# Expert rows in units of 64, two units per step in the column halves of TensorE

**Profile.** The page is one execution under the profiler, slowest core; times in us unless marked ns, Lnnn a source line. Parts: engine busy times, 40 slices in busy tenths (PEclk is TensorE's granted clock), DMA queues, the critical chain, the costliest instruction groups (busy, mean ns, idle before and its releaser), DMA issues. The chain is left out here.

```text
span 4619.5 us, 62772 instructions
## 1 busy us (share of the span) xinstructions
PE 3725.0 (81%) x25816; PEld 2209.5 (48%) x25816; DVE 1465.2 (32%) x2905; ACT 745.4 (16%) x1306; POOL 668.0 (14%) x459
## 2 busy tenths in 40 slices
PE   5399985889976839999992589985895929999991
PEld 1166643788863414444441344544783514444440
DVE  0301102676766631111115421003565731111116
ACT  0000012223212201111112000113561201111102
POOL 0000003232231210000004000002242320000004
PEclk9699977999987869999996699997897959999995
DMA  9952122112116268888885421117625248888874
GB/s 400 363 217 82 60 89 97 63 36 68 39 34 202 77 231 338 328 339 337 331 322 191 137 76 59 64 54 156 155 73 180 87 159 335 333 332 337 339 291 182
DMA packets 346642, 877.17 MB, mean 190 GB/s; under 512 B 69157, under 2 KB 154165, under 8 KB 340686
## 3 DMA queue, kind: packets, MB, share of 16 engines
q1 hardware_dynamic: 293376, 675.89, 41.9%
q0 software_dynamic: 39648, 151.87, 8.2%
q10 hardware_dynamic: 13392, 46.13, 2.5%
HBM read 694.76 MB, written 183.29 MB: 190 GB/s over the span
## 5 line engine op out<-in xcount | busy, mean ns | idle before, releaser
L1885 PE MATMUL moe_ps_h<-moe_wi,moe_xT 128*128 128x512 f32 x2112 | 922.0, 595 | 18.6 <-DMA moe_wi<-in_moe_w_in_dram 18.6
L1885 PEld LDWEIGHTS moe_ps_h<-moe_wi,moe_xT 128*128 128x128 f32 x2112 | 398.7, 191 | 494.8 <-issue 494.8
L1904 PE MATMUL moe_ps_y<-moe_wo,moe_hT 128*128 128x512 f32 x1056 | 464.2, 593 | 0.0
L2349 PE MATMUL qkv_ps<-qkv_hh,qkv_wr 128*128 128x512 f32 (+1 forms) x1152 | 385.3, 492 | 22.1 <-DVE qkv_qsT L2299 19.6
L394 PE MATMUL mix_ps<-mix_mix,mix_wr 128*128 128x344 f32 x1152 | 336.0, 455 | 22.0 <-issue 22.0
L1962 DVE TENSOR_TENSOR moe_h<-moe_sg,moe_ps_h 128x512 f32<-128x512 f32 x66 | 45.4, 688 | 914.1 <-PE moe_ps_h L1885 914.1
L1904 PEld LDWEIGHTS moe_ps_y<-moe_wo,moe_hT 128*128 128x128 f32 x1056 | 195.9, 191 | 220.6 <-issue 220.6
L2349 PEld LDWEIGHTS qkv_ps<-qkv_hh,qkv_wr 128*128 128x128 f32 x1152 | 194.4, 196 | 213.2 <-issue 190.2
L394 PEld LDWEIGHTS mix_ps<-mix_mix,mix_wr 128*128 128x128 f32 x1152 | 220.7, 192 | 136.8 <-issue 24.2
L1727 PE MATMUL post_ps_mm<-post_wo,post_zt 128*128 128x512 f32 x576 | 275.5, 636 | 0.0
L1855 POOL DMA_DIRECT2D moe_X<-t_xs_d x66 | 34.8, 528 | 1394.0 <-PE moe_ps_x L1866 1377.2
(11 more groups left out here) (381 smaller groups left out, 4974.8 us busy)
## 6 DMA issues: line engine op xcount, KB each, us to landing
moe_wi<-in_moe_w_in_dram SPq DMA_DIRECT2D x66, 4096.0 KB, 16.1
moe_wo<-in_moe_w_out_dram SPq DMA_DIRECT2D x66, 2048.0 KB, 13.5
ada_w<-in_ada_w_dram SPq DMA_DIRECT2D x32, 1536.0 KB, 37.0
moe_X<-t_xs_d POOLq DMA_DIRECT2D x70, 512.0 KB
t_ysl_d<-moe_y ACTq DMA_DIRECT2D x68, 512.0 KB, 8.0
t_xs_d<-mix_z POOLq DMA_DIRECT2D x1, 25600.0 KB
t_proj_d<-mix_ev POOLq DMA_DIRECT2D x48, 516.0 KB
wkv_raw<-t_proj_d SPq DMA_DIRECT2D x40, 516.0 KB
```

Source lines behind the costliest of these rows:

```text
L1885: ins = pe.matmul(ps_h[:, half], xT[:, j, k, :], wi[:, j, k, half * DE:(half + 1) * DE], start=(k == 0), stop=(k == KC - 1))
L1904: ins = pe.matmul(ps_y[:, half], hT[:, k, :], wo[:, 1 - j, k, half * 512:(half + 1) * 512], start=(k == 0), stop=(k == KE - 1))
L2349: ins = pe.matmul(ps[n % 2][:, s, 0:w], wr[:, n % 4, k, :], hh[:, 0, k, s * 512:s * 512 + w], start=(k == 0), stop=(k == KC - 1))
```

**Timings so far.**

| what | value |
|---|---|
| time, median of 3 (lowest to highest) | 4616.48 us (4613.24 to 4618.18) |
| the profiled execution's own time | 4621.16 us |
| its span | 4619.5 us |
| TensorE busy (matmul) | 3725.0 us, 81% |
| VectorE / ScalarE / GpSimd busy | 1465.2 / 745.4 / 668.0 us |
| HBM read / written | 694.76 / 183.29 MB |
| mean granted TensorE clock | 0.889 |

**Task.**

```python
def moe_ffn(h, router_w, router_b, w_in, w_out):      # N_EXPERTS 32, TOP_K 2, D 1024, D_EXPERT 512
    ...
    counts = jnp.bincount(flat_e, length=N_EXPERTS)
    ...
    def expert_block(args):
        tok, e = args
        gt, up = jnp.split(x_pad[tok] @ w_in[e], 2, axis=-1)
        return (jax.nn.silu(gt) * up) @ w_out[e]
    y_slots = lax.map(expert_block, (slot_tok.reshape(n_blocks, blk), blk_exp))
    ...
    y = jnp.zeros((n + 1, D), jnp.float32).at[slot_tok].add(y_slots)[:n]
```

**Modification.** Experts' rows now come in units of 64 slots, at least one per expert, without gaps between experts. A step takes two units. TensorE multiplies the first unit in the left column half of the array and the second in the right one, with the products of the two halves issued in turn. Both halves take their own moving data: the first unit's weights straight from a ring of three experts' buffers (the slot is read from a table), the second unit's through six fixed buffers ("lane"), into which ScalarE and VectorE copy the weights in 12 parts of 128x1024 values per step. SyncE loads w_in and GpSimd loads w_out, once for each of the 32 experts, with at most two loads of either in flight. ScalarE now loads the rows. A loop body covers four units (two steps), and the number of bodies is the number of units over four, rounded up. The routing computes the units' table in place of the blocks' and sets free the scatter before it computes the tables.

```diff
+UNIT, NU, RING, LANE = 64, 64, 3, 6
...
-                for jj in range(8):
-                    link(dve.tensor_scalar(cmp_[:, jj, 0:TT * 2], RK[:], 128.0 * (jj + 1), None, ALU.is_ge))
...
+                wide16 = lambda x: x.rearrange("p (e o) -> p e o", o=1).broadcast_to([P, NE, 16])
+                link(dve.tensor_copy(cnt[:], ps_lg[:]))
+                link(dve.tensor_tensor(cmp_[:], wide16(cnt[:]), th[:, 0:16].rearrange("p (o j) -> p o j", o=1).broadcast_to([P, NE, 16]), ALU.is_gt))
+                link(dve.tensor_reduce(nu[:], cmp_[:], AX, ALU.add))
+                link(dve.tensor_scalar(nu[:], nu[:], 1.0, None, ALU.add))
+                link(dve.tensor_tensor_scan(incl[:], ones[:, 0:NE], nu[:], 0.0, ALU.mult, ALU.add))
+                link(dve.tensor_tensor(ub[:], incl[:], nu[:], ALU.subtract))
+                ubb = ub[:].rearrange("p (o e) -> p o e", o=1).broadcast_to([P, TT, NE])
+                link(dve.scalar_tensor_tensor(out=sel[:], in0=ubb, scalar=float(UNIT), in1=ps_rk, op0=ALU.mult, op1=ALU.add))
+                link(dve.tensor_tensor(ta[:], oh[:], sel[:].rearrange("p t (o e) -> p t o e", o=1).broadcast_to([P, TT, 2, NE]), ALU.mult))
                 link(dve.tensor_reduce(RK[:], flat(ta[:]), AX, ALU.add))
...
+                dve.tensor_copy(tixi[:], tixf[:]).then_inc(s_tix, 1)
...
+    e = np.arange(NE)
+    step = np.where(e < NE - 1, (e + 1) % RING - e % RING, 0)
+    out["k_unit"] = np.concatenate([i[:, None] - 2, np.broadcast_to(step, (P, NE))], 1).astype(one)
...
+        wi = A.sb("wi", [P, RING, KC, 2 * DE])
+        wo = A.sb("wo", [P, RING, KE, D])
+        lane = A.sb("lane", [P, LANE, 2, 512])
...
+        names = ("u0", "u1", "u2", "gate", "u4", "u5", "u6", "up", "xT", "u8", "y0", "u10", "y1", "hT")
+        used = ("u0", "u1", "u2", "gate", "u4", "u5", "u6", "up", "u8", "y0", "u10", "y1")
+        pe_ = Steps(A.sem("pe_steps"), [f"{n}_{j}" for j in range(2) for n in names])
+        names = ("c7", "silu", "c9", "c11", "n1", "y0", "n3", "n5", "hT")
+        ac_ = Steps(A.sem("act_steps"), [f"{n}_{j}" for j in range(2) for n in names])
+        names = ("c6", "c8", "c10", "h", "xT", "n0", "n2", "n4", "y1")
+        dv_ = Steps(A.sem("dve_steps"), [f"{n}_{j}" for j in range(2) for n in names])
+
+        def part(q, slot):
+
+            src, m = (wi, q) if q < 8 else (wo, q - 8)
+            half, k = (m // 4, 2 * (m % 4)) if q < 8 else (m // 2, 2 * (m % 2))
+            return src[:, ds(slot, 1), k:k + 2, half * 512:(half + 1) * 512].rearrange("p o k n -> p (o k) n")
+
+        def slot_of(eng, u):
+
+            return eng.value_load(units[0:1, ds(u * 2, 1)], min_val=0, max_val=RING - 1)
...
+                for e in range(NE):
+                    if e == RING:
+                        sp.wait_ge(s_k, 48)
+                    if e >= RING:
+                        sp.wait_ge(s_ind, past(sp, e - RING))
+                    sp.dma_start(wi[:, e % RING], W_IN[e].rearrange("(k p) n -> p k n", p=P)).then_inc(s_wi[e % RING], 16)
+                    if e:
+                        sp.wait_ge(s_wi[(e - 1) % RING], 16 * ((e - 1) // RING + 1))
+                        sp.sem_inc(s_in, 1)
+                sp.wait_ge(s_wi[(NE - 1) % RING], 16 * ((NE - 1) // RING + 1))
+                sp.sem_inc(s_in, 1)
...
+                for e in range(NE):
+                    if e == RING:
+                        pool.wait_ge(s_k, 48)
+                    if e >= RING:
+                        wait_at(pool, s_outd, past(pool, e - RING) + 2, s_nil)
+                    pool.dma_start(wo[:, e % RING], W_OUT[e].rearrange("(k p) n -> p k n", p=P)).then_inc(s_wo[e % RING], 16)
+                    if e:
+                        pool.wait_ge(s_wo[(e - 1) % RING], 16 * ((e - 1) // RING + 1))
+                        pool.sem_inc(s_out, 1)
+                pool.wait_ge(s_wo[(NE - 1) % RING], 16 * ((NE - 1) // RING + 1))
+                pool.sem_inc(s_out, 1)
...
+                column = lambda c: slice(c * UNIT, c * UNIT + UNIT)
+                def transposes(j, past_w_in=None):
                     for k in range(KC):
                         ins = pe.transpose(ps_x[:, k // 4, (k % 4) * P:(k % 4 + 1) * P], X[:, j, k * P:(k + 1) * P], ident[:])
+                        if k == 0 and past_w_in is not None:
+                            ins.then_inc(past_w_in, 2)
+                    return ins
+                def pair(out, lhsT, q, slot, start, stop):
+                    src, m = (wi, q) if q < 8 else (wo, q - 8)
+                    half, k0 = (m // 4, 2 * (m % 4)) if q < 8 else (m // 2, 2 * (m % 2))
+                    for i in range(2):
+                        k = k0 + i
+                        rhs = src[:, ds(slot, 1), k, half * 512:(half + 1) * 512].rearrange("p o n -> p (o n)")
+                        pe.matmul(out[column(0), half], lhsT[:, k, column(0)], rhs, start=start and i == 0, stop=stop and i == 1)
+                        ins = pe.matmul(out[column(1), half], lhsT[:, k, column(1)], lane[:, q % LANE, i],
+                                        start=start and i == 0, stop=stop and i == 1)
                     return ins
                 pe.wait_ge(s_x[0], 16)
                 transposes(0).then_inc(s_x0, 1)
+                pe.wait_ge(s_c0, LANE)
                 with pe.Fori(0, n) as i:
+                    old, old_ready = slot_of(pe, i * 4), ready_of(pe, i * 4 + 1)
                     for j in range(2):
+                        now, now_ready = slot_of(pe, i * 4 + (2 * j + 2)), ready_of(pe, i * 4 + (2 * j + 3))
+                        ac_was = lambda n: (ac_.wait if j else ac_.wait_before)(pe, f"{n}_{1 - j}", i, apart=s_nil)
+                        dv_was = lambda n: (dv_.wait if j else dv_.wait_before)(pe, f"{n}_{1 - j}", i, apart=s_nil)
+                        def copied(q):
+                            eng_, was = (ac_, ac_was) if q % 2 else (dv_, dv_was)
+                            if q < LANE:
+                                was(f"n{q}")
+                            else:
+                                eng_.wait(pe, f"c{q}_{j}", i, apart=s_nil)
+                        dv_was("xT")
+                        if j == 0:
                             pe.wait_ge(s_x0, 2)
+                        pe.wait_ge(s_in, now_ready)
+                        for q in range(8):
+                            if q == 0:
+                                ac_was("silu")
+                            if q == 4:
+                                dv_was("h")
+                            copied(q)
+                            pe_.step(f"{used[q]}_{j}", pair(ps_h, xT[:, j], q, now, q % 4 == 0, q % 4 == 3))
                         pe.wait_ge(s_x[1 - j], i * 16 + 16 + 16 * j)
+                        pe_.step(f"xT_{j}", transposes(1 - j, s_ind))
+                        if j == 0:
                             pe.wait_ge(s_z, 1)
+                        ac_was("hT")
+                        pe.wait_ge(s_out, old_ready)
+                        for q in range(8, 12):
+                            if q == 8:
+                                ac_was("y0")
+                            if q == 10:
+                                dv_was("y1")
+                            copied(q)
+                            pe_.step(f"{used[q]}_{j}", pair(ps_y, hT, q, old, q % 2 == 0, q % 2 == 1))
+                        dv_.wait(pe, f"h_{j}", i, apart=s_nil)
                         for k in range(KE):
                             ins = pe.transpose(ps_a[:, k * P:(k + 1) * P], h[:, k * P:(k + 1) * P], ident[:])
+                            if k == 0:
+                                ins.then_inc(s_outd, 2)
+                        pe_.step(f"hT_{j}", ins)
+                        old, old_ready = now, now_ready
...
+                copy = lambda q, slot: act.activation(lane[:, q % LANE], part(q, slot), ACT.Copy)
+                act.wait_ge(s_x0, 1)
+                act.dma_start(X[:, 0], T["xs_d"][2 * P:3 * P, :]).then_inc(s_x[0], 16)
+                first = slot_of(act, 3)
+                act.wait_ge(s_in, ready_of(act, 3))
+                for q in range(1, LANE, 2):
+                    copy(q, first).then_inc(s_c0, 1)
                 with act.Fori(0, n) as i:
+                    old, old_ready = slot_of(act, i * 4 + 1), ready_of(act, i * 4 + 1)
+                    now, now_ready = slot_of(act, i * 4 + 3), ready_of(act, i * 4 + 3)
                     for j in range(2):
+                        after, after_ready = slot_of(act, i * 4 + (2 * j + 5)), ready_of(act, i * 4 + (2 * j + 5))
+                        def copied(name, q, slot, freed):
+                            pe_.wait(act, f"{freed}_{j}", i, apart=s_nil)
+                            ac_.step(f"{name}_{j}", copy(q, slot))
+                        copied("c7", 7, now, "u1")
+                        pe_.wait(act, f"gate_{j}", i, apart=s_nil)
+                        (dv_.wait if j else dv_.wait_before)(act, f"h_{1 - j}", i, apart=s_nil)
```

(160 more changed lines are left out.)

108 lines of the change are left out of this document (29 added, 79 removed).

**Forecast.** The prediction took the expert phases' bound to move from TensorE to the weight loads, about 660 us per layer. From 4616 us it took 186 us for these phases and 12 us for routing: 4418 us, range 4290 to 4530.

**Outcome.** The kernel now needs 4.3% less time.

The changed kernel took 4419.45 us (median of 4 runs, 4409.63 to 4426.01) against 4617.33 us before (4 runs): ratio 0.957, 95% interval 0.955 to 0.959. The forecast was 4418 us.

What follows compares the result with a forecast made beforehand.

Steps and rivals of the forecast that it cites:

- Column halves overlap, a step stays near 22 us.: Expert phases, TensorE: products in the two column halves run at the same time, so a two-unit step stays near 22 us.
- 24 to 26 steps per layer.: Expert phases: 64-row units total about 48 per layer, half a unit per expert included, so 24 to 26 steps.
- The bound moves to the loads, 604 us per layer plus 35 for mixing and 20 for the start, 660 us.: Expert phases: 227 MB at 376 GB/s need about 604 us; 35 us for mixed limits and 20 us start added.
- A start of 20 us.: Start of each layer's expert phase, which needs the first experts and copies: 20 us added per layer.
- The copies fit into a step.: Expert loop: six parts of somewhat over 1 us on each of ScalarE and VectorE fit into a step.
- The shorter routing chain gives some 6 us per layer: Routing: a shorter chain saves some 6 us per layer, estimated from the removed operations.
- A lower granted clock would eat part of the gain.: Expert steps: TensorE starved between steps gets a lower clock, copies arrive late, part of the gain goes; no separate chance.

**Why the prediction was right.**

The main cause: two units of 64 rows share the array, one in each column half, and run at the same time. A step that holds two units takes 22.7 us where a step with one block took 21.92 us, so the expert stages need 46 steps instead of 66. That would save 66 x 21.92 - 46 x 22.7 = 403 us; the two stages became 205.5 us shorter. Steps that wait for weights took back 154 us of it (61 and 93 us), and a later first product about 34 us. With all products in one half, a step took 43.1 us and the kernel 5310 us, 685 us more than the kernel before.

Point by point:

- *"Column halves overlap, a step stays near 22 us."* Right: 22.7 us. The evidence was in the trace before, in another phase: twelve records on 32-column parts in 1.91 us. The Trainium skill, "TensorEngine Tiling (Array Packing)", Key Properties, says that different tiles can execute in parallel; by that rule the runs agree, with 43.1 us in one half against 22.7 us in two, a factor of 1.90. The same list of the Trainium skill says that a change of tiling mode drains TensorE. No run isolated that; a fed step is 0.6 to 1.0 us longer than before, and without the copies still 22.5 to 22.7 us.
- *"24 to 26 steps per layer."* Right for layer 0 with 24, two too high for layer 1 with 22. The count took half a unit on top per expert, which was too much for layer 1's tokens.
- *"The bound moves to the loads, 604 us per layer plus 35 for mixing and 20 for the start, 660 us."* Measured 661.9 and 648.8 us. The sum is right, its parts less so. The 604 us took the queue's rate before, 376 GB/s; in a long step the engines moved 390 GB/s, at which 227 MB need 582 us. The loads do not bound the whole stage (DMA share 0.88); they bound six of layer 0's 24 steps, five of 33 to 35.5 us and one of 26.7 us, and eleven of layer 1's 22. One of about 34 us had the DMA engines at a share of 0.99 and 390 GB/s, which is 13.3 MB: two experts' weights, 12.6 MB, and some rows. In a fed step of 23 us they moved 319 GB/s, 7.3 MB: one expert and 1 MB of rows. That a ring of three is too short to level this out is not shown; no run had a longer one. Loading half of the bytes cut layer 0's stage by 47.9 us, and taking the copies away cut nothing (665.5 us). Without the copies TensorE still waited 54.9 us (57.8 with them), now by name for the loads. Seen from TensorE, layer 0's stage is 35.3 us to the first product, 24 x 22.7 = 545 us of steps, 61 us by which the long steps exceed that, and 21 us at the end.
- *"A start of 20 us."* Mis-sized, if it stands for TensorE's rest: the first product on w_in came 35.3 us after the stage began, against 18.4 us before. The six copies that it waits for began 28.1 us after the stage's beginning, when a load had landed, and ended at 31.0 us; what the last 4.3 us were spent on the trace doesn't name. During these 35 us the DMA engines were full (share 0.99), so as a loss of loading time the start cost little.
- *"The copies fit into a step."* Right: in the loop ScalarE needs 1.05 us and VectorE 0.69 us per part of 128x1024 values, and without them layer 0's stage is not shorter.
- *"The shorter routing chain gives some 6 us per layer."* Right: 7.4 and 7.3 us (from the running sums of the assignments to the first load of the expert stage, 49.1 and 47.2 us before, 41.7 and 39.9 us after).
- *Left out:* the change also starts the fill of the experts' output buffer with zeros at block 17 instead of 33. This is a line of the whole diff that the excerpt above does not show. Put into the kernel before alone it cost about 15 us (10 to 21): ScalarE's waits for stores in the mixing phase rose from 15.2 to 37.2 us. In the changed kernel the last product of the mixing came 14.5 us later and the routing began 10.0 us later.
- *Why the number fits so well.* The expert stages gained 205.5 us and not 186. Of these 19.5 us, 10.2 are an error in the base: the prediction took the stages before as 775 and 731 us, by the boundaries used here they took 780.1 and 736.1. The routing gained 14.7 and not 12 us. Against that stand the fill's 10.0 us and 3.5 us between the stages, which gives the 206.8 us of the profiled pair but for rounding, and that pair lies 8.9 us further apart than the medians. So the hit within 2 us is in part luck.
- *"A lower granted clock would eat part of the gain."* The clock did fall, from 0.99 to 0.93 in layer 0's stage and from 0.98 to 0.90 in layer 1's. In a long step it was 0.85: after a rest of 9.06 us five pairs of records start 0.85 to 0.90 us apart (1.2 GHz), the next follows after 0.67 us and from then on they come every 0.43 us (2.4 GHz), about 2 us lost in all. This falls into steps that wait for loads anyway; in two fed steps looked at it was 1.00. What it costs by itself was not measured.

**What to carry to other kernels.**

If a product has 64 rows on the stationary side, as here, a second one can run beside it in the other column half for nearly nothing (22.7 us per step against 21.92), but fewer compute steps pay only until the loads per step bind: compare bytes and time step by step, not as a mean: here 6 of 24 steps waited while the mean share of the DMA engines was 0.88. A wait that names a copy or an eviction can be a load's wait handed on; look at what that engine waited for before shortening it. And read the small lines of a diff: a bigger fill in another phase cost about 15 us when it was made alone.

**What the runs showed of the hardware.**

TensorE ran records of the other column half ahead of the program's order: with eight records in a row in one half, it started the following part's in the other half after the first four. A step grew only from 22.7 to 26.5 us, where 37.5 us had been expected if only records at the border of two parts overlapped. An experiment that is to take the overlap away must leave the other half empty.
